# Recurrent chain of a hybrid layer: gate products on separate rows, and new places for the work of the next pair

## The diff under test

The last 32 rows of `g2` are loaded twice, on partitions 0 to 31 and 32 to 63, and the gate's input tile is made on both, so that the two halves' 32-row products use different rows. The pieces are cut anew (head sum of squares in two, gate by rows and not by halves of the tokens), and the low-rank pieces come one step earlier. On ScalarE the gate's eviction moves behind the m4 evictions, the decays behind those of b3, and the sample vectors behind the state's eviction. The sample vectors' transposes move from chain steps 4 and 5 to 6 and 7. VectorE makes each side's m2 copy and sum together.

```diff
--- before.py
+++ after.py
@@ -222,8 +222,8 @@
         first_step = [0]
 
         in_turn = lambda names: [(x, s) for x in names.split() for s in (0, 1)]
-        STEPS = {"solve_pe": [("s3", 0), ("v", 0), ("s3", 1), ("v", 1)] + in_turn("n4 p3 m m2 m4 b3 g"), "solve_act": in_turn("m m2 m4 b3"),
-                 "solve_dve": in_turn("n2 p2 p3 m ix m2 ix2 m4 g")}
+        STEPS = {"solve_pe": in_turn("s3 v n4 p3 m m2 m4 b3 g"), "solve_act": in_turn("m m2 m4 b3"),
+                 "solve_dve": in_turn("n2 p2 p3 m ix") + [("m2", 0), ("ix2", 0), ("m2", 1), ("ix2", 1)] + in_turn("m4 g")}
 
         def after(name, step, n, s):
 
@@ -805,7 +805,7 @@
 
             def ahead(q):
 
-                pe.wait_ge(S["lw_landed"], 64 * q + 64)
+                pe.wait_ge(S["lw_landed"], 80 * q + 80)
                 for h in BOTH:
                     if h:
                         pe.wait_ge(S["lora_ev"], 4 * q + 1)
@@ -818,16 +818,20 @@
                 pe.wait_ge(S["sq_ready"], q + 1)
                 for h in BOTH:
                     last = nc.tensor.matmul(ps[:, 6 + h, 0:HALF], headsum, SQ[:, halves[h]], start=True, stop=True)
-                last.then_inc(S["ss_mm"], 1)
-                yield
+                    if h:
+                        last.then_inc(S["ss_mm"], 1)
+                    if h or q:
+                        yield
                 pe.wait_ge(S["ss_max"], q + 1)
                 for h in BOTH:
                     nc.tensor.matmul(ps[:, 6 + h, 0:HALF], LW[:, 1], ZT[:, 37, halves[h]], start=True, stop=False)
-                    last = nc.tensor.matmul(ps[:, 6 + h, 0:HALF], LW[0:32, 2], ZT[0:32, 38, halves[h]], start=False, stop=True)
-                    if h:
-                        last.then_inc(S["lora_mm"], 1)
-                    if h or q:
-                        yield
+                if q:
+                    yield
+                for h in BOTH:
+                    rows = slice(32 * h, 32 * h + 32)
+                    last = nc.tensor.matmul(ps[:, 6 + h, 0:HALF], LW[rows, 2], ZT[rows, 38, halves[h]], start=False, stop=True)
+                last.then_inc(S["lora_mm"], 1)
+                yield
                 pe.wait_ge(S["lora_ev"], 4 * q + 4)
                 pe.wait_ge(S["bonus_in"], q + 1)
                 for h in BOTH:
@@ -966,6 +970,7 @@
                                 pe.wait_ge(S["o_ev"], 2 * p)
                         elif half and p:
                             pe.wait_ge(S["wkv_ev"], p)
+                            pe.wait_ge(S["sv_ev"], p + 1)
                             if p == 1:
                                 pe.wait_ge(xt_ev, XT_EV + 3)
                         for i in range(2):
@@ -995,22 +1000,23 @@
                     return last
 
                 for s in BOTH:
-                    n = 2 * p + s + 1
-                    pe.wait_ge(S["gram_ev"], 4 * n - 1)
+                    pe.wait_ge(S["gram_ev"], 4 * (2 * p + s + 1) - 1)
                     for c in range(SC):
                         each_head(4 * s, c * CHUNK, CHUNK, NA[s][:, 0, c], NL[s][:, 0, c])
                         last = each_head(4 * s, 256 + c * CHUNK, CHUNK, NL[s][:, 0, c], NA[s][:, 0, c])
                     last.then_inc(S["solve_pe"], 1)
-                    pe.wait_ge(S["gram_ev"], 8 * p + 5)
+                    if s == 0:
+                        pe.wait_ge(S["tok_ev"], 4 * p + 4)
+                        next(pieces, None)
+                for s in BOTH:
                     pe.wait_ge(S["tok_ev"], 4 * p + (4, 2)[s])
                     for c in range(SC):
                         last = each_head(2 + s, c * CHUNK, CHUNK, NA[s][:, 1, c], KV[s][:, 1, c])
                     last.then_inc(S["solve_pe"], 1)
-                    if s == 0:
-                        next(pieces, None)
+                next(pieces, None)
                 for s in BOTH:
                     n = 2 * p + s + 1
-                    pe.wait_ge(S["s3_ev"], 4 * p + 1 + 2 * s)
+                    pe.wait_ge(S["s3_ev"], 4 * p + 1 + s)
                     pe.wait_ge(S["gram_ev"], 4 * n)
                     pe.wait_ge(S["solve_dve"], after("solve_dve", "n2", n, s))
                     products(s, (0, 64, lambda c: NN[s][:, 1, c], lambda c: NN[s][:, 0, c]),
@@ -1024,7 +1030,7 @@
                 for s in BOTH:
                     n = 2 * p + s + 1
                     pe.wait_ge(S["solve_dve"], after("solve_dve", "p3", n, s))
-                    pe.wait_ge(S["s3_ev"], 4 * p + 2 + 2 * s)
+                    pe.wait_ge(S["s3_ev"], 4 * p + 3 + s)
                     products(s, (0, 64, lambda c: P3T[s][:, c], lambda c: NL[s][:, 1, c]),
                              (128, 64, lambda c: NL[s][:, 1, c], lambda c: P3T[s][:, c]),
                              (256, 128, lambda c: P3T[s][:, c], lambda c: TB[s][:, 0:2, c])).then_inc(S["solve_pe"], 1)
@@ -1108,23 +1114,21 @@
                         state_alone(g + 2)
                     for late in ((2, 3), (4,), (5,), (6, 7))[g] if g < 4 else ():
                         out_alone(late)
-                    if p + 1 < PAIRS and 4 <= g < 6:
-                        if g == 4:
+                    if p + 1 < PAIRS and g >= 6:
+                        if g == 6:
                             pe.wait_ge(S["ab_ready"], p + 2)
                             pe.wait_ge(S["exp_ev"], 3 * p + 6)
                         else:
                             pe.wait_ge(S["o_ev"], 2 * p + 1)
-                        for j in range(3 * g - 12, 3 * g - 9):
+                        for j in range(3 * g - 18, 3 * g - 15):
                             last = turn_vector(j, (3, 1)[j // 4])
-                        if g == 5:
+                        if g == 7:
                             last.then_inc(S["sv_mm"], 1)
                 pe.wait_ge(S["chain_ev"], 8 * p + 9)
-                if p + 1 < PAIRS:
-                    pe.wait_ge(S["sv_ev"], p + 2)
-                each_head(3, 0, CHUNK, ST[0], id64).then_inc(S["wkv_mm"], 1)
+                each_head(6, 0, CHUNK, ST[0], id64).then_inc(S["wkv_mm"], 1)
                 if p == 0:
                     pe.wait_ge(S["o_ev"], 2)
-                    pe.wait_ge(S["wkv_ev"], 1)
+                    pe.wait_ge(S["sv_ev"], 2)
                     for r in range(9):
                         last = nc.tensor.transpose(ps[0:RW_TILES, 3 + r // 4, r % 4 * P:(r % 4 + 1) * P], LAST_IN[:, :, r], ident)
                     last.then_inc(xt_mm, 1)
@@ -1836,6 +1840,8 @@
                 if 2 <= n < 5:
                     rows, m, func = ((32, 38, ACT.Sigmoid), (64, 36, ACT.Tanh), (P, 37, ACT.Sigmoid))[n - 2]
                     act.wait_ge(shifted, n - 1)
+                    if rows == 32:
+                        nc.scalar.activation(ZT[32:64, m, :], ZT[0:32, m, :], func)
                     nc.scalar.activation(ZT[0:rows, m, :], ZT[0:rows, m, :], func).then_inc(lora_act, 1)
 
             sample_vectors(0)
@@ -1857,11 +1863,13 @@
                 for s in BOTH:
                     act.wait_ge(S["solve_pe"], after("solve_pe", "s3", 2 * p + s + 1, s))
                     nc.scalar.activation(NN[s], bank(4 * s), ACT.Copy).then_inc(S["s3_ev"], 1)
+                    if more and s == 0:
+                        low_rank(p + 1, 0)
+                for s in BOTH:
                     act.wait_ge(S["solve_pe"], after("solve_pe", "v", 2 * p + s + 1, s))
                     nc.scalar.activation(TB[s][:, 1], bank(2 + s)[:, 0], ACT.Copy).then_inc(S["s3_ev"], 1)
-                    if more:
-                        low_rank(p + 1, s)
                 if more:
+                    low_rank(p + 1, 1)
                     decay_scale(p + 1)
                     nc.scalar.preload_act_table_set("natural_log_exp_and_others")
                 for s in BOTH:
@@ -1872,28 +1880,28 @@
                 for s in BOTH:
                     act.wait_ge(S["solve_pe"], after("solve_pe", "m2", 2 * p + s + 1, s))
                     nc.scalar.activation(chunks(M2_TB[s][:, 0:4], 0), parts_x(s, 0), ACT.Copy).then_inc(S["solve_act"], 1)
-                if more:
-                    gate(p + 1)
                 for s in BOTH:
                     act.wait_ge(S["solve_pe"], after("solve_pe", "m4", 2 * p + s + 1, s))
                     nc.scalar.activation(chunks(MM_B[s][:, 1:4], 0), parts_x(s, 1), ACT.Copy).then_inc(S["solve_act"], 1)
                 if more:
-                    decays(p + 1)
+                    gate(p + 1)
                 for s in BOTH:
                     act.wait_ge(S["solve_pe"], after("solve_pe", "b3", 2 * p + s + 1, s))
                     nc.scalar.activation(TB[s][:, 0:2].rearrange("p k (b c) n -> p k b (c n)", b=2),
                                          ps[:, 4 * s:4 * s + 2, 256:512].rearrange("p b (k m) -> p k b m", m=P), ACT.Copy).then_inc(S["solve_act"], 1)
+                if more:
+                    decays(p + 1)
                 if p + 2 < PAIRS:
                     nc.scalar.preload_act_table_set("exp_and_others")
```

(16 more changed lines are left out.)

## The program it belongs to

```
w = -softplus(-(w0 + tanh(w_lo) @ w2)) - 0.5;  decay = exp(-exp(w))
a = sigmoid(a0 + a_lo @ a2)
g = sigmoid(g_lo) @ g2                  # g_lo has 160 columns = 128 + 32
kk = k * k_k;  k = k * (1 + (a - 1) * k_a);  kk = kk / norm(kk)
# per head and token
sa = S @ (-kk)
S  = S * decay + sa (kk * a)^T + v k^T
o  = S @ r
bonus = sum(r * k * r_k) * v
out = (group_norm(o) + bonus) * g
```

## Baseline

| | us |
|---|---|
| median of 3 runs (2969.76 to 2973.7) | 2971.11 |
| profiled execution | 2967.75 |
| span of its trace | 2966.1 |
| TensorE busy | 2882.1 (97%) |
| VectorE busy | 2001.7 (67%) |
| ScalarE busy | 829.9 (28%) |

### One profiled run, no edit

The page is one execution under the profiler, slowest core; times in us unless marked ns, Lnnn a source line. Parts: engine busy times, 40 slices in busy tenths (PEclk is TensorE's granted clock), DMA queues, the critical chain, the costliest instruction groups (busy, mean ns, idle before and its releaser), DMA issues.

```text
span 2966.1 us, 54207 instructions
## 1 busy us (share of the span) xinstructions
PE 2882.1 (97%) x20990; PEld 2330.6 (79%) x20990; DVE 2001.7 (67%) x3846; ACT 829.9 (28%) x2012; POOL 299.8 (10%) x530
## 2 busy tenths in 40 slices
PE   8999999999999999999999999999999999999997
PEld 7888877777765777877888888888888877878776
DVE  4444477779996333397767676666767689787887
ACT  1000155521156433032222222222222243222234
POOL 0000011100004554060000000000000000000002
PEclk9999999999999999999999999999999999999999
DMA  7233100032206898503232332323232344242222
GB/s 193 74 85 86 31 12 14 12 100 57 86 23 210 279 288 247 172 15 126 84 124 97 107 119 85 133 72 132 84 124 97 106 141 161 91 136 91 91 91 75
DMA packets 338067, 322.64 MB, mean 109 GB/s; under 512 B 20601, under 2 KB 323686, under 8 KB 336408
## 3 DMA queue, kind: packets, MB, share of 16 engines
q1 hardware_dynamic: 323284, 278.66, 30.2%
q0 software_dynamic: 14528, 40.52, 4.3%
HBM read 296.37 MB, written 22.74 MB: 108 GB/s over the span
## 4 chain that ended last, share of the span: by engine, by line
PE 48%; DVE 4%; issue 1%; ACT 1%; POOL 0%; DVEq 0%; POOLq 0%; ACTq 0%
PE ps L1466 48%; POOL BIG L3751 0%; DVE BIG L2992 0%; DVE BIG L3000 0%; DVE BIG L3010 0%; PE ps L1751 0%; PE ps L1460 0%; DVE DA L2893 0%; DVE DA L2882 0%; DVE DA L2888 0%; DVE BIG L2913 0%; DVE DA L2903 0%; DVE DA L2879 0%; DVE DA L2900 0%; DVE BIG L2885 0%
## 5 line engine op out<-in xcount | busy, mean ns | idle before, releaser
L1466 PE MATMUL ps<-BIG,UA 128*128 128x272 f32 x2288 | 539.0, 392 | 0.4 <-ACT UV L2152 0.4
L1466 PEld LDWEIGHTS ps<-BIG,UA 128*128 128x128 f32 x2288 | 434.6, 190 | 90.5 <-issue 1.1
L1466 PE MATMUL ps<-XT,UA 128*128 128x272 f32 x1400 | 332.9, 393 | 0.0
L1466 PEld LDWEIGHTS ps<-XT,UA 128*128 128x128 f32 x1400 | 267.0, 191 | 55.4
L1466 PE MATMUL ps<-BIG,DA 128*128 128x272 f32 x1200 | 294.9, 394 | 9.7 <-ACT UV L2253 3.2
L1466 PEld LDWEIGHTS ps<-BIG,DA 128*128 128x128 f32 x1200 | 227.5, 191 | 60.5 <-issue 12.3
L792 PE MATMUL ps<-XT,W 128*128 128x272 f32 x768 | 178.7, 392 | 0.8 <-ACT W L1896 0.8
L792 PEld LDWEIGHTS ps<-XT,W 128*128 128x128 f32 x768 | 145.5, 190 | 34.6 <-issue 4.8
L3741 POOL COPY CVT<-GP 128x2 f32<-128x2 f32 x44 | 15.4, 350 | 1002.2 <-DVE GP L3190 819.7
L1466 PE MATMUL ps<-BIG 128*128 128x272 f32 x432 | 110.3, 397 | 5.1 <-DVE BIG L3102 5.0
L1466 PEld LDWEIGHTS ps<-BIG 128*128 128x128 f32 x432 | 82.7, 193 | 23.7 <-issue 6.7
(11 more groups left out here) (665 smaller groups left out, 5339.4 us busy)
## 6 DMA issues: line engine op xcount, KB each, us to landing
BIG<-in_w_up_dram SPq DMA_DIRECT2D x176, 512.0 KB, 5.7
W<-in_w_in_dram SPq DMA_DIRECT2D x38, 1024.0 KB, 5.8
BIG<-in_w_down_dram SPq DMA_DIRECT2D x96, 384.0 KB, 3.7
W<-in_cache_k_dram SPq DMA_DIRECT2D x128, 128.0 KB, 3.3
W<-in_cache_k_dram POOLq DMA_DIRECT2D x128, 128.0 KB, 3.4
W<-in_cache_v_dram SPq DMA_DIRECT2D x128, 128.0 KB, 3.4
W<-in_cache_v_dram POOLq DMA_DIRECT2D x128, 128.0 KB, 3.4
h_keep<-H SPq DMA_DIRECT2D x22, 544.0 KB, 2.7
```

The source lines that it names most:

```text
L1466: last = nc.tensor.matmul(ps[:, bank, 0:HALF], weights[:, k], x[:, k], start=start and k == 0, stop=k == kc - 1, skip_group_check=not start)
```

## Expected

TensorE was taken as the limit in the eight head pairs, but only while its program order has something ready. Terms: 6.5 + 8 - 5.7 - 1, about 8 us slower: 2979 us, range 2973 to 2985.

## Timing with the edit

Run time stayed within half a per cent, up by 0.2%.

| | before | after |
|---|---|---|
| median of 20 runs, us | 2970.4 | 2975.6 |
| lowest to highest, us | 2965.03 to 2974.08 | 2971.65 to 2980.57 |
| span of the profiled execution, us | 2966.1 | 2975.2 |

The changed kernel takes 1.002 times as long, 95% interval 1.0014 to 1.0026: 5.2 us more by the medians. It is slower clear of noise, and by less than the spread of single runs of either kernel.

A forecast was written before the change was run, and what follows sets the result against it.

The forecast's parts named there:

- The top of the pair: Start of each next pair: first products wait for the sample vectors' evictions, 1.2 us a pair, some 8 us in seven.
- The bonus product: Bonus product waits behind the gate's later eviction: 1.2 us, 0.3 returning, so 0.9 us a pair, 6.5 us over seven.
- The saving: 32-row products side by side cost 0.72 us, not 1.43: 0.7 us a pair and once in the projection, 5.7 us.
- The small waits: Waits around the first four steps, about 0.3 us each, are removed and added; 1 us more taken as saved.
- within 0.2%: Forecast outcome that the whole kernel's time stays within 0.2% of before: chance 0.28, beside faster 0.08 and slower 0.64.
- The strongest case against: Both ScalarE waits fall in TensorE's idle time before transitions and the pair's first eviction: 2965 us; faster 0.08, within 0.2% 0.28.
- the savings alone: What remains of the forecast if both ScalarE waits cost nothing: 2965 us.

## Review

### Why the prediction was right in its direction and too high by 3 us

The prediction was 2979 us, 8 us slower; measured were 2975.6 us, 5.2 us slower (ratio 1.002, 1.0014 to 1.0026).

**The main cause.** Two pieces of ScalarE's work were moved behind others while TensorE's waits for them stayed where they were. With both waits taken out of the changed kernel it ran in 2965.91 us, 9.7 us less by the medians (10.7 by the ratios to the kernel before), and 5.3 us under the 2971.19 us of the kernel before in the same session. So everything else in the change is a gain, and the two waits turn it into the loss. The size of that gain is less certain than its sign. In the profiles the seven pairs took 229.51 us without the two waits and 231.65 before, 2.1 us less, and about half of that is a fall of TensorE's granted clock that only the kernel before had there. In the first five of these pairs, at a granted clock of 1.00 in both, it is 164.65 against 165.46 us. The fastest executions are 2964.22 and 2965.01 us.

**The top of the pair.** The prediction had the next pair's first products wait 1.2 us for the sample vectors' evictions, because the wait at the top of the loop had not moved with them, some 8 us in seven pairs. The trace has 1.10 us six times, and 1.1 us ahead of the last-token transposes of the first pair, 7.7 us in all; at the last place it had waited 0.4 us before. That makes 7.3 us new. The wait ahead of the transposes stayed in every run. With the wait at the top kept for the first pair alone the kernel took 2970.52 us, 5.1 us less by the medians and 7 us by the ratios; the seven pairs of its profile took 3.4 us less, for 6.6 us of idle time taken away.

**The bonus product.** It was to stand 1.2 us behind the gate's eviction, with 0.3 us coming back later, 6.5 us in seven pairs (seven times 0.9 is 6.3). The trace has 7.8 us of idle time in seven pairs, 1.11 us each, and the wait before the second transition that was to vanish (1.8 us in seven) did. That makes 6.0 us. With the gate's eviction put back ahead of the two m4 evictions the kernel took 2973.78 us, 1.8 us less by the medians and 4 us by the ratios, by itself not clear of noise; the seven pairs of its profile took 3.4 us less. So here too only a part of the idle time was won back.

**The saving.** Two 32-row products were to cost 0.72 us instead of 1.43. They cost 4.4 us in six pairs, 0.73 us, and before 8.6 us in six, so both sizes were right, but not the reason. With the products still together and on the same rows they took 7.1 us in six pairs; separate rows bring 0.45 us of the 0.7 in a pair, the end of the alternation between 32-row and 128-row products the other 0.25. In whole time the kernel took 2980.39 us with the products on the same rows, 4.8 us more by the medians, where 0.45 us in eight places makes 3.6. The Trainium skill, TensorEngine Tiling (Array Packing), section Tiling Modes, says that a change of tiling mode drains the engine. By that rule alternating shapes must cost more than grouped ones, and the trace agrees: 8.6 against 7.1 us for the same 24 instructions. The prediction left out what follows for the other pieces: the gate's 128-row products fell from 8.7 to 7.1 us in six pairs, and the head sum of squares, cut in two, rose from 7.1 to 8.7 us. These two cancel. The low-rank products rose from 8.7 to 9.2 us, and were back at 8.7 with the top wait removed; why is open.

**The small waits.** The prediction took 1 us as saved. Gone are the waits of the head sum for the low-rank evictions (2.4 us) and of the n4 products for the sum with the identity (2.2 us); new is 2.0 us (3.4 after, 0.9 + 0.5 before) in front of the products of the first solve step, which v of the first side used to cover in part. The chain's waits for VectorE's state evictions went from 4.8 to 4.0 us. That is 3.4 us saved. Against it, gaps without a releaser, apart from the pair tops, rose from 4.1 to 5.5 us. The net is 2 us, twice the 1 us of the prediction.

**What made it too high.** With the sizes that the traces show, the same sum gives 7.3 + 6.0 - 5.6 - 2.0 = 5.7 us, close to the 5.2 measured. So the forecast of 8 us was too high by 0.7 at the pair tops, 0.5 at the bonus product and 1 us in the small waits; the mechanism was the one forecast. The range and the direction held, though 1.002 lies on the very edge of the "within 0.2%" that had a chance of 0.28. The strongest case against, that TensorE would have waited anyway, did not come: both waits stand in the trace. The 2965 us that it gave to the savings alone is near the 2965.91 measured with both waits removed, but about half of the gain that the profiles show in the pairs is clock, which no term of the prediction was about.

**What the prediction had no term for.** TensorE loses time at places where, with few exceptions, the trace has no wait for a semaphore. These gaps came to 4.1 us before, 5.5 with the change, 9.0 with the top wait removed, and 9.4 with both removed. The idle time of the two waits was 6.6 and 7.8 us, less about 2 us that returns before the second transition, so 12 to 13 us; taking them out won 8.5 us in the seven pairs, and 3.9 us had come back as such gaps. A wait that is taken away is worth its idle time only as far as the next limit allows.

### What to carry to other kernels

When work of an engine is moved, go through every wait for its semaphore: here the new, later wait was added and the old one at the top of the loop left standing. Without the old one the kernel took 5 to 7 us less, of which 3.4 us show in the profiled pairs. Do not expect all the idle time of a wait back when it is removed, and before a difference of a few microseconds is put down to the program, compare the granted clock of the same stretch in both profiles. An eviction that frees a bank for the next product belongs ahead of evictions that have more time, in the order of the engine that makes it. Keep small matmuls of one row shape together, and give those that use few rows different rows: each brought a part of the saving.

### What the runs showed of the hardware

- The same twenty-four 32-row instructions (32 x 272, float32) kept TensorE busy for 8.6 us when they alternated two and two with 128-row ones, for 7.1 us four and four on the same rows, and for 4.4 us four and four on two sets of rows. Within four of one shape on the same rows the second follows the first after 0.33 us and the others after 0.23; where the shape changed after two, all followed after 0.32 to 0.33.
- TensorE has gaps of 0.2 to 2.0 us, most often in the products at the start of a pair, which no event in the profile ends. Between 375 and 650 us, and apart from the waits at the pair tops, the six profiles have 57 of them, and the traces tie them to the fetch of instructions. TensorE's instructions come in packets of 16384 bytes, 55 of them for the 14018 instructions between 409 and 641 us before, so one for some 255. Each of the 57 gaps stands at the same place of such a block: counted from the kernel's start with its semaphore instructions, the matmul behind the gap has a number that leaves 193 to 195 when divided by 256. And every one ends 2.1 to 3.2 us after a packet began, where of the 271 gaps with a known releaser only 59 do. The Trainium skill, Runtime: NRT & Kernel Launch, section Instruction fetch mechanics, says that this fetch is hidden because dispatch is slower than the refill. In these traces, with some 60 matmuls and weight loads in a microsecond, it is not always hidden: 4.1 to 9.4 us of 275. No run changed the instruction stream to test this, and why more of it shows when other waits are removed stays open. In the second pair the gap was 0.29 to 0.58 us in the three kernels that wait at its top, and 1.16 and 0.88 us in the two where that wait was removed.
- TensorE's granted clock fell for a few microseconds once or twice in the seven pairs of each profile, but in none of the pairs with both waits removed. Each of these falls began at a gap of 1.1 to 2.0 us or within 1.3 us after one; but gaps of 1.39 and 1.25 us with both waits removed were followed by none. Over the runs of the kernel before, the time follows the mean granted clock: 2965.01 to 2970.9 us at 0.994 and 2980.83 us at 0.989. With both waits removed it does not: 2965.76 to 2966.3 us at 0.991, 2965.04 at 0.994.
